# The latent attention of the two merges: gate halves begin one step earlier, branch products close the loop, heads are taken in pairs

### What is the reference?

```python
def mixer_sublayer(x, w_in, b_gate, kv_g, w_uk, w_uv, conv_w, w_branch, w_out, rel_bias):
    (qa, ckv, iq, ik, iw, qs, ks, vs, cb, cc, ch, ga, gb, gc) = jnp.split(x @ w_in, offsets, axis=-1)
    ckv = rms_norm_2(ckv, kv_g)
    y_a = dsa_branch(qa, ckv, iq, ik, iw, w_uk, w_uv, rel_bias)
    y_b = stick_breaking_branch(qs, ks, vs)
    y_c = short_conv_branch(cb, cc, ch, conv_w)
    merged = (sigmoid(ga + b_gate[0]) * (y_a @ w_branch[0])
              + sigmoid(gb + b_gate[1]) * (y_b @ w_branch[1])
              + sigmoid(gc + b_gate[2]) * (y_c @ w_branch[2]))
    return merged @ w_out
# in dsa_branch, for each head h:
    q_lat = einsum('bshd,hdc->bshc', q, w_uk) * (64 ** -0.5)   # 64 -> 128
    logits = q_lat @ kv.T + bias, masked
    o_lat = softmax(logits) @ kv
    o = einsum('bshc,hcd->bshd', o_lat, w_uv)                  # 128 -> 64
```

### What does the change do?

The two lists that place the gate halves are new: the first half gate tile comes at t = -1, behind the first queries, two come at t = 0, and one at each step from 1 to 9. At t = 10 and 11 the loop has one branch product each, which stood behind the loop before. The queries of two heads are computed one right after the other, in every second step, and so are the outputs of two heads, which now stand ahead of the latent output of their step. ScalarE reads the queries in pairs, and its and VectorE's places for the gates follow the new list.

```diff
--- before.py
+++ after.py
@@ -281,7 +281,8 @@
 
 
     FILLERS = (("conv", 0), ("conv", 1), ("conv", 2), ("gate", 0), ("conv", 3), ("conv", 4), ("conv", 5), ("gate", 1))
-    LATENT_GATES = {1: 2, 3: 3, 5: 4, 7: 5, 9: 6, 11: 7}
+    LATENT_GATES = {0: 2, 1: 3, 3: 4, 5: 5, 7: 6, 9: 7}
+    HALF_GATES = {-1: (0,), 0: (1, 2), **{t: (t + 2,) for t in range(1, 10)}}
     BRANCHES = (1, 2, 0)
 
 
@@ -1125,6 +1126,10 @@
             pe.wait_ge(sig("latent_weights"), 32 * (l_ + 1))
             pe.wait_ge(sig("merge_loaded"), 32 * (l_ + 1))
             stick_parts = len(halves)
+
+            def branch_tile(n, i):
+                proj_T(("branch", l_, n, i), [A["w_branch_2"][l_, i][:, n * S:n * S + S]], 4, yh, yl, k0=4 * i)
+
             for t in range(-1, 8 + 4):
                 if 2 <= t < 10:
                     u = t - 2
@@ -1139,11 +1144,19 @@
                     for tb in range(TB):
                         mm(o[:, keys_of[tb]], ql[:, t % 2, tb * P:tb * P + P], ckT[:, 0:P * (tb + 1)], True, True,
                            ("S", unit[0] + t) if tb == 1 else None)
-                if t + 1 < 8:
-                    u = t + 1
-                    r = slice(64 * (u % 2), 64 * (u % 2) + 64)
-                    o = take(("ql", l_, u))
-                    mm(o[:, 0:S], uk[r, u // 2, :], qaT[r, u // 2, :], True, True, ("ql", l_, u))
+                if t % 2 and t < 7:
+                    for u in (t + 1, t + 2):
+                        r = slice(64 * (u % 2), 64 * (u % 2) + 64)
+                        o = take(("ql", l_, u))
+                        mm(o[:, 0:S], uk[r, u // 2, :], qaT[r, u // 2, :], True, True, ("ql", l_, u))
+                if t >= 5 and t % 2:
+                    await_read(("lat", l_, t - 5), ("lat", l_, t - 4))
+                    name = ("ya", l_, (t - 5) // 2)
+                    o = take(name, "acc")
+                    for u in (t - 5, t - 4):
+                        mm(o[64 * (u % 2):64 * (u % 2) + 64, 0:S], uv[:, u, :], olat[:, u % 2, :], True, True,
+                           name if u % 2 else None)
+                    parts(name)
                 if 3 <= t <= 10:
                     u = t - 3
                     await_read(("T", unit[0] + u))
@@ -1151,26 +1164,21 @@
                     for kb in range(TB):
                         mm(o[:, kb * P:S], ckn[:, kb, :], probT[:, u % 2, kb * S:min(kb * S + S, W3)], kb == 0, kb == 1,
                            ("lat", l_, u) if kb == 1 else None)
-                if t >= 4:
-                    u = t - 4
-                    await_read(("lat", l_, u))
-                    name = ("ya", l_, u // 2)
-                    o = take(name, "acc") if u % 2 == 0 else ps[where[name][0]]
-                    mm(o[64 * (u % 2):64 * (u % 2) + 64, 0:S], uv[:, u, :], olat[:, u % 2, :], True, True,
-                       name if u % 2 else None)
-                    if u % 2:
-                        parts(name)
-                if t >= 0:
-                    gate = half_gate(l_, 2 + t // 2, t % 2, gate if t % 2 else None)
+                for half in HALF_GATES.get(t, ()):
+                    gate = half_gate(l_, 2 + half // 2, half % 2, gate if half % 2 else None)
+                if t >= 10:
+                    await_parts(stick_parts)
+                    branch_tile(0, BRANCHES[t - 10])
             unit[0] += 8
             base = len(halves)
             for n in range(4):
                 for pos, i in enumerate(BRANCHES):
                     if 3 * n + pos >= 8:
                         gate_tile(l_, 3 * n + pos)
-                    if n == 0:
-                        await_parts(base if i == 0 else stick_parts)
-                    proj_T(("branch", l_, n, i), [A["w_branch_2"][l_, i][:, n * S:n * S + S]], 4, yh, yl, k0=4 * i)
+                    if n == 0 and i == 0:
+                        await_parts(base)
+                    if n or i == 0:
+                        branch_tile(n, i)
                 parts(("merged", l_, n), in_bank=False)
             wo = A["w_mix_out_2"][l_]
             await_parts(base + 2)
@@ -1693,9 +1701,10 @@
                         ins = act.activation(prob[:, g % 2, keys_of[tb]], logit[:, g % 2, keys_of[tb]], ACT.Exp,
                                              bias=nmax[:, g % 2, tb:tb + 1], accum_out=psum_e[:, g % 2, tb:tb + 1])
                     ins.then_inc(sig("exp_done"), 1)
-                if t + 1 < 8:
-                    o = get(("ql", l_, t + 1))
-                    free(("ql", l_, t + 1), act.activation(ql[:, (t + 1) % 2, :], o[:, 0:S], ACT.Copy))
+                if t % 2 and t < 7:
+                    for u in (t + 1, t + 2):
+                        o = get(("ql", l_, u))
+                        free(("ql", l_, u), act.activation(ql[:, u % 2, :], o[:, 0:S], ACT.Copy))
                 if t >= 4 and t % 2:
                     name = ("ya", l_, (t - 4) // 2)
                     o = get(name)
```

### What does the profiler show before the change?

One profiled execution on the slowest core, in us unless ns is written; L12 is line 12 of the kernel. 1 busy time (PEld: TensorE's weight loads), 2 busy tenths in 40 slices (PEclk: granted clock), 3 DMA queues, 4 the chain that ended last, 5 costly groups with the idle time before them and its releaser, 6 DMA issues.

```text
span 2299.5 us, 38342 instructions
## 1 busy us (share of the span) xinstructions
PE 2245.3 (98%) x16093; PEld 2069.8 (90%) x16093; DVE 1444.8 (63%) x1679; ACT 1063.2 (46%) x1288; POOL 109.7 (5%) x176
## 2 busy tenths in 40 slices
PE   8899999999999999999999999999999999999998
PEld 8878899888898998998998998998998998998996
DVE  6777555668746556566765677566456765677554
ACT  3454544436454443453455455453453455454442
POOL 3120000000000000000002000000000012000000
PEclk9999999999999999999999999999999999999999
DMA  6565546653645565565543664565566553575553
GB/s 211 175 200 166 174 157 201 220 159 111 201 147 180 188 223 179 189 206 188 184 148 103 199 223 154 194 197 200 190 189 210 175 165 104 175 234 167 182 178 119
DMA packets 348219, 411.90 MB, mean 179 GB/s; under 512 B 11404, under 2 KB 280904, under 8 KB 347920
## 3 DMA queue, kind: packets, MB, share of 16 engines
q1 hardware_dynamic: 338880, 377.19, 51.1%
q0 software_dynamic: 9168, 32.26, 4.4%
HBM read 406.51 MB, written 5.00 MB: 179 GB/s over the span
## 4 chain that ended last, share of the span: by engine, by line
PE 88%; DVE 6%; ACT 3%; issue 2%; DMA 0%; DVEq 0%; POOL 0%; ACTq 0%
PE bank L354 88%; ACT wh L1222 1%; DVE wl L1742 1%; DVE qkT L2014 1%; PE bank L1188 0%; DVE en_l L1742 0%; ACT prob L1302 0%; ACT en_h L1222 0%; DVE x L1856 0%; DMA lamt<-in_odd_lambda 0%; DVE z L1851 0%; DVE qkT L2012 0%; DVE nmax L1894 0%; DVE stat L1817 0%; PE bank L1192 0%
## 5 line engine op out<-in xcount | busy, mean ns | idle before, releaser
L1742 DVE TENSOR_TENSOR wl<-raw,wh 128x2048 fp32r<-128x2048 f32 (+1 forms) x352 | 763.0, 2173 | 530.0 <-ACT wh L1222 450.5
L354 PE MATMUL bank<-xl,wh 128*128 128x256 f32 x3144 | 879.4, 280 | 14.9 <-issue 8.8
L354 PE MATMUL bank<-xh,wl 128*128 128x256 f32 x3144 | 872.1, 277 | 0.0
L354 PE MATMUL bank<-xh,wh 128*128 128x256 f32 x3144 | 872.0, 277 | 0.0
L1222 ACT ACTIVATE wh<-raw 128x2048 fp32r<-128x2048 f32 (+1 forms) x352 | 637.7, 1817 | 313.1 <-PE bank L354 303.7
L354 PEld LDWEIGHTS bank<-xl,wh 128*128 128x128 f32 x3144 | 592.0, 188 | 29.2 <-issue 22.4
L354 PEld LDWEIGHTS bank<-xh,wl 128*128 128x128 f32 x3144 | 592.1, 188 | 0.7 <-issue 0.2
L354 PEld LDWEIGHTS bank<-xh,wh 128*128 128x128 f32 x3144 | 591.9, 188 | 0.2
L354 PE MATMUL bank<-wl,hh 128*128 128x512 f32 x528 | 205.9, 390 | 0.0
L354 PE MATMUL bank<-wh,hh 128*128 128x512 f32 x528 | 205.5, 389 | 0.0
L354 PE MATMUL bank<-wh,hl 128*128 128x512 f32 x528 | 205.5, 389 | 0.0
(11 more groups left out here) (386 smaller groups left out, 3171.2 us busy)
## 6 DMA issues: line engine op xcount, KB each, us to landing
raw<-in_ffn_w_in SPq DMA_DIRECT2D x80, 1024.0 KB, 5.2
raw<-in_w_mix_in SPq DMA_DIRECT2D x56, 1024.0 KB, 5.3
raw<-in_ffn_w_gu SPq DMA_DIRECT2D x40, 1024.0 KB, 5.3
raw<-in_ffn_w_out SPq DMA_DIRECT2D x40, 1024.0 KB, 5.1
raw<-in_ffn_w_down SPq DMA_DIRECT2D x20, 1024.0 KB, 5.1
raw<-in_mem_wkv SPq DMA_DIRECT2D x16, 1024.0 KB, 5.5
raw<-in_even_w_in SPq DMA_DIRECT2D x13, 1024.0 KB, 5.7
raw<-in_w_branch SPq DMA_DIRECT2D x24, 512.0 KB, 3.4
```

The source lines that it names most:

```text
L354: ins = pe.transpose(o, a, b) if transpose else pe.matmul(o, a, b, start=start, stop=stop)
L1742: dve.tensor_tensor(part_of(t, 1), raw_tile(t), part_of(t, 0).bitcast(F32), ALU.subtract)\
```

### How long did it take before?

| | |
|---|---|
| time, median of 3 runs | 2301.71 us (2299.67 to 2303.29) |
| profiled execution, its own time | 2301.3 us |
| its span | 2299.5 us |
| PE busy | 2245.3 us (98%) |
| PEld busy | 2069.8 us (90%) |
| VectorE (DVE) busy | 1444.8 us (63%) |
| ScalarE (ACT) busy | 1063.2 us (46%) |
| DMA, mean | 179 GB/s |
| `wh` copy of a tile, ACT L1222 | 352 times, mean 1817 ns |
| `wl` subtraction of a tile, DVE L1742 | 352 times, mean 2173 ns |
| chain that ended last | PE 88%, DVE 6%, ACT 3%, issue 2% |

### What happened to the run time?

About level: a run takes 0.42% less time than it did.

The changed kernel takes 2291.22 us (median of 5 runs, 2289.64 to 2294.63), against 2301.71 us before (5 runs as well, 2299.67 to 2303.29). The ratio is 0.9958 with a 95% interval of 0.9944 to 0.9973, so it is faster by 0.42% or 9.7 us (6 to 13 us).

What follows compares the result with a forecast made beforehand. The prediction took TensorE to bound the kernel where the change acts. Its terms, 8.4 us from pairs plus 1.5 from waits minus 1 for new waits, gave 8.9 us less: 2292.8 us, range 2287.0 to 2299.0 us.

Steps and rivals of the forecast that it cites:

- What bounds the stage: Latent loops: TensorE is the bound, PE busy 98% of the span, so matmul time removed comes off nearly whole.
- two heads side by side: Query and output pairs in the latent loops: the second head is nearly free, 8.4 us saved over two merges.
- The size of that term: Four query pairs save up to 2.5 us and four output pairs 2.3 us per merge; 4.2 of 4.8 counted.
- the waits for the query copy: PE's 2.9 us of waits for ScalarE over both merges fall by about 1.5 us, though one wait can return.
- new waits of the output pairs for VectorE: In the latent loops, output pairs wait for the scaled latent output on VectorE, costing about 1 us.
- hide the split of the last output: Branch products at the loop's end need no softmax and should cover the last output's split; no separate size given.
- The strongest way to slower: Split, softmax and query copy bound the loop: odd steps wait 1.5 us or more, 2306 us; chance of slower 0.04.

### Why was the prediction right, and which of its terms were off?

**What bounds the stage.** The prediction said that TensorE bounds the latent loops, so that matmul time taken away there comes off the end. That held. Between the last output of the stick-breaking branch and the late gate tile (the gate tile behind the eighth branch product) each merge became 5.8 and 5.5 us shorter (85.20 to 79.43 and 79.68 us), and the span fell by 10.8 us (2299.5 to 2288.7).

**The main cause: two heads side by side.** The prediction said that the second head of a pair is nearly free, because the query products of even and odd heads use different rows of the array and the output products different columns. This is the cause of the measured gain. A query pair takes 0.63 us and an output pair 0.58 us, what one head took before. With both query heads forced into rows 0 to 63 and all else equal, the pair took 1.05 us. That is 0.42 us more, but still 0.21 us less than two single queries: two thirds of what a query pair saves need the different rows, one third comes from standing next to each other. For the output pairs, which use different columns, no run tells these two parts apart. With the new places of gates and branch products but single heads, the kernel took 2302.46 us, a ratio of 1.0006 (0.9996 to 1.0015) to the kernel before. With the pairs alone and the old places it took 2294.66 us, a ratio of 0.9969 (0.9958 to 0.9981). The Trainium skill (TensorE: Matmul & The Clock Gate, "Part 3: Packing small matmuls — row/col tiling") says that small matmuls at different tile positions run concurrently in the array, and that a weight load overlaps matmuls in flight only where the row group differs. The trace agrees for the rows: 0.63 us in different halves against 1.05 us in the same half.

**The size of that term was too small.** I counted 4.2 us per merge, just under the 4.8 us of four second queries and four second outputs. With the pairs alone each merge lost 4.1 us although its waits grew by 1.7 us, so the matmul time shrank by about 5.8 us. The missing 1.0 us lies in the full-array products beside the small ones. With the pairs alone the scores of a merge took 5.54 us to their next starts instead of 6.22 us, and the latent outputs 5.50 us instead of 6.21 us (waits taken out); the other groups took 0.3 us more.

What such a product takes depends on its neighbours. Scores take 0.75 us to the next start ahead of a query group, but 0.65 us ahead of a latent output. The transpositions of the probabilities (`ident,prob`) take 0.42 us ahead of an output pair, but 0.33 us ahead of a latent output. So a half-array product costs the full one ahead of it 0.1 us more. The full one behind it also pays: in the kernel before a latent output takes 0.85 us behind a query (1231.46 to 1232.31 us), but 0.75 us behind scores (1248.66 to 1249.41 us). Pairs have half as many such places. In the timeline of PE of the kernel before:

```profile
1248.01 0.82 PE L354 MATMUL bank<-ckT,ql 128*128 128x128 f32 x4
1248.66 0.82 PE L354 MATMUL bank<-probT,ckn 128*128 128x256 f32 x4
1249.41 0.65 PE L354 MATMUL bank<-olat,uv 128*64 128x256 f32 x2
```

and of the kernel after:

```profile
1212.03 0.82 PE L355 MATMUL bank<-ckT,ql 128*128 128x128 f32 x4
1212.50 0.47 PE L355 MATMUL bank<-xl,wh 128*128 128x256 f32 x1
...
1237.95 0.82 PE L355 MATMUL bank<-ckT,ql 128*128 128x128 f32 x4
1238.70 0.70 PE L355 MATMUL bank<-qaT,uk 64*128 64x256 f32 x4
...
1253.04 0.49 PE L355 MATMUL bank<-ident,prob 128*128 128x128 f32 x3
1253.37 0.82 PE L355 MATMUL bank<-probT,ckn 128*128 128x256 f32 x4
...
1257.04 0.49 PE L355 MATMUL bank<-ident,prob 128*128 128x128 f32 x3
1257.46 0.65 PE L355 MATMUL bank<-olat,uv 128*64 128x256 f32 x4
```

Scores followed directly by a gate half, which the kernel before never had, take only 0.47 us (0.57 us behind a wait). Part of that comes back, as the first matmul of the gate half then takes 0.31 us to the next instead of 0.22 us. Why the rest is saved stays open. The Trainium skill (TensorEngine Tiling (Array Packing), "Key Properties") says that a change of tiling mode drains TensorE. The 0.1 us agree with that in direction, though no run here separates a drain from other costs of the change.

**The waits.** I expected the waits for the query copy to fall by 1.5 us. They fell by 0.9, from 2.9 to 2.0 us. The wait at the first scores is gone, since a gate half now lies between. The later ones are back at about 0.5 us each, twice per merge, as the prediction feared: the steps are shorter, and each query copy still stands behind a softmax that a weight split delays (in the first merge a split of 2.29 us on VectorE from 1218.90 us, the softmax on ScalarE from 1222.34 us, the copy at 1223.23 us, the scores at 1223.65 us). This also explains why the new places are worth more beside the pairs than alone: with the pairs alone these waits were 2.5 us in the first merge, in the changed kernel 1.0 us.

**A step that missed.** I expected about 1 us of new waits of the output pairs for VectorE. There are none in the list of PE's waits. In their place the late gate tile waits 2.19 and 2.17 us where it waited 1.51 us, 1.3 us over both merges. The prediction also said that the branch products in the loop hide the split of the last output. No wait for that split stands in the list, but none did before either. What the branch products do is bring the combining of the branches close behind the last attention output. ScalarE opened the last two gates (1.15 us) between that output and the next weight split, VectorE's combining waited behind that split, the high part of the second merged tile came late, and the late gate tile's split stands behind it. The low part of that split ends at 1287.10 us, the tile starts at 1287.20 us:

```profile
1282.28 0.63 ACT L1261 ACTIVATE oh<-logit 128x512 fp32r<-128x512 f32 x1 [4.15 <-DVE logit L2406]
1282.82 2.84 ACT L1230 ACTIVATE wh<-raw 128x2048 fp32r<-128x2048 f32 x2
```

```profile
1284.81 2.29 DVE L1751 TENSOR_TENSOR wl<-raw,wh 128x2048 fp32r<-128x2048 f32 x1 [1.17 <-ACT wh L1230]
```

With the two sigmoids one step earlier the wait was 1.50 us again, though the total time showed no gain from it (2291.53 us, ratio 0.9952, 0.9935 to 0.9968). Moving only VectorE's first multiplication ahead left it at 2.20 us, so VectorE's own order was not the reason.

**The sum.** 8.9 us were forecast, made of 8.4 for the pairs, 1.5 for covered waits and 1.0 back. Measured in the two loops: about 11.6 us for the pairs, 0.9 us for query waits and 1.3 us back, which is 11.2, against 11.3 us read directly. The median says 9.7 us with an interval of 6 to 13, and the profiled pair 10.8. The right total owes something to two errors that stood against each other: the pairs were worth more, and the waits gave back more. The strongest way to slower, a loop bound by split, softmax and query copy at 1.5 us or more per odd step, did not occur; the pairs alone came to 1.43 us in one step of each merge, which is where the new places of the gate halves earned their keep.

### What carries over to other kernels?

Look in the timeline for small matmuls that use half of the array's rows or columns and stand alone between full ones: put two that lie in different halves directly behind each other, and the second can cost next to nothing, as here, while the changes between full and half products also get fewer. Two in the same half are worth less: here they saved 0.21 of 0.63 us. Price such a pair from a place in the same trace where it is already laid out like that, and add the time that the neighbours lose. When work moves ahead in one engine's order, read again what the other in-order engines have between their next two deadlines; here two sigmoids of 1.15 us, moved into idle time, took back the 0.7 us by which the change had lengthened a wait, in each of the two merges.

### What did the runs show of the hardware that was not expected?

The same products ran at two spacings. In code that the change doesn't touch, with the granted clock at 1.00 in all of them, the kernel before started 155 matmuls between 1116 and 1134 us and 214 between 1296 and 1320 us (columns: window, its length, busy time and instructions of PE, PEld, DVE, ACT and POOL, granted clock of PE, DMA share, GB/s):

```profile
1116.00:1134.00 18.00, 18.00 (x155) 18.00 (x154) 17.03 (x46) 9.29 (x9) 0.00 (x0) 1.00 0.38 118
1296.00:1320.00 24.00, 24.00 (x214) 24.00 (x214) 14.52 (x13) 11.64 (x13) 0.00 (x0) 1.00 0.68 222
```

and the kernel after the other way round, 159 and 206:

```profile
1116.00:1134.00 18.00, 18.00 (x159) 18.00 (x160) 16.96 (x50) 9.53 (x10) 0.00 (x0) 1.00 0.37 112
1296.00:1320.00 24.00, 24.00 (x206) 24.00 (x205) 13.42 (x12) 11.28 (x13) 0.00 (x0) 1.00 0.66 209
```

Start to start these are 113 and 118 ns, held for whole weight tiles and changed only at some interruption. Each such stretch of some 24 us is worth 1 us either way, so effects of that size can't be told from the total. Over the whole part ahead of the first merge's stretch, which all seven profiled kernels have in common, they took between 1206.91 and 1210.97 us. What sets the spacing was not found.

The granted clock fell once in the kernel after behind the wait of a late gate tile, in the second merge:

```profile
1978.27:1981.69 3.42, 3.42 (x19) 3.42 (x18) 3.31 (x4) 1.92 (x1) 0.00 (x0) 0.50 0.73 213
```

PE had waited 2.17 us up to 1977.59 us; then the clock stood at its lower level of 1.2 GHz for 3.4 us, matmuls came 213 ns apart instead of 113, and about 1.6 us were lost. In the profiled executions of the four kernels where this gate tile waited 2.1 to 2.2 us (the changed kernel, and it with single heads, with both query heads in the same rows, and with the first combining moved ahead) the clock fell behind one of the two waits each time, and behind none in the three where it waited 1.5 us. Seven executions don't prove a rule, and the kernel before had two falls of its own elsewhere (granted clock 0.57 from 1406 to 1410 us and 0.60 from 2102 to 2106 us) that the kernel after had not.
